# Masking left-out key blocks by a VectorE minimum instead of a TensorE bias product, in a hybrid attention block

## The edit

The bias product and its selector are gone. The table of kept blocks now holds 3e38 for kept and 0 for left out. It is written to DRAM and read back with each row spread over 64 partitions, which gives a bf16 mask tile of 128x512 for every key tile; the tiles lie in the other key head's key and value buffers. After the exponential of a masked step VectorE takes the minimum of it and its mask tile, two steps after the score in the plan. The values follow five steps behind the scores (four before), with eight buffers `PX` (six before). The quarters run in the order 3, 4, 1, 2 for each key head, and the dense blocks beside them are placed anew: QA1 beside quarters 3 and 4 of the first key head and K1_V1 beside 1 and 2; ZA0 and then KB_VB for the second. The compressed units of the next quarter sit in the last three selected and window units of a quarter, instead of one in each unit behind a selected one. There are five accumulators in place of four.

```diff
@@ plan of stage A
-LA = 4
-NPX = 6
+LA = 5
+MUL_AT = 2
+NPX = 8
+def masked(s):
+    u = s.u
+    return u.br == 1 and u.Q >= 2 and mask_from(s) < s.hi
+
+def mask_from(s):
+    return s.lo + 128 if s.kt >= 4 * s.u.Q else s.lo
...
-    groups = [(k, Q) for k in range(2) for Q in range(NQG)]
+    groups = [(k, Q) for k in range(2) for Q in (2, 3, 0, 1)]
     longs, inside = [], {}
     for n in range(len(groups)):
-        for g, br in ((0, 2), (1, 2), (2, 2), (0, 1), (3, 2), (1, 1), (2, 1), (3, 1)):
+        for g, br in ((0, 2), (1, 2), (2, 2), (3, 2), (0, 1), (1, 1), (2, 1), (3, 1)):
             longs.append((n, g, br))
-    for i, (n, g, br) in enumerate(longs):
-        if br == 1 and n + 1 < len(groups):
-            inside[i + 1] = (n + 1, g, 0)
-    inside[0], inside[1] = (0, 2, 0), (0, 3, 0)
+    for n in range(len(groups) - 1):
+        inside[8 * n + 5] = [(n + 1, 0, 0)]
+        inside[8 * n + 6] = [(n + 1, 1, 0)]
+        inside[8 * n + 7] = [(n + 1, 2, 0), (n + 1, 3, 0)]
+    inside[0] = [(0, 2, 0), (0, 3, 0)]
...
+        u.acc = (4 * n + g) % 5
...
         if i < len(steps):
             o.add("s", steps[i])
+        if MUL_AT <= i < len(steps) + MUL_AT and steps[i - MUL_AT].masked:
+            o.add("mul", steps[i - MUL_AT])
...
-        _w = [v for v in AU if v.br == 1 and v.k == _u.k and v.Q == _u.Q and v.g == 0][0]
-        NBT_AT[_w.steps[0].f - 7] = _u
-        NBT_BY.add(_w.steps[0].f - 3)
         TOPK_AT[_u.steps[0].f + LA + 1] = _u
+        NBT_AT[_u.steps[0].f + LA + 6] = _u
+        NBT_BY.add(_u.steps[0].f + LA + 12)
...
-    merge(o, "attn_a", ASTEP, [(0, K1_STEP - 1, [(K1_V1, t) for t in range(NT)] + [(QA1, t) for t in range(NT)],
-                      {17: [("load", "w_kbvb")]}),
-                     (K1_STEP, NA + LA - 1, [(KB_VB, t) for t in range(NT)] + [(ZA0, t) for t in range(NT)],
-                      {0: [("load", "w_za0")], 17: [("load", "w_qb0")]})], LA)
+    merge(o, "attn_a", ASTEP, [(0, begins(0, 0) - 1, [(QA1, t) for t in range(NT)], {}),
+                               (begins(0, 0), K1_STEP - 1, [(K1_V1, t) for t in range(NT)],
+                                {1: [("load", "w_za0")]}),
+                               (K1_STEP, begins(1, 0) - 1, [(ZA0, t) for t in range(NT)],
+                                {1: [("load", "w_kbvb")]}),
+                               (begins(1, 0), NA + LA - 1, [(KB_VB, t) for t in range(NT)],
+                                {1: [("load", "w_qb0")]})], LA)
@@ SyncE: the table to DRAM, the mask tiles from it
+        elif it[0] == "nbt":
+            u = it[1]
+            e.wait_ge(p.act_selb, u.sel + 1)
+            e.dma_start(out=p.nb_d[u.sel], in_=p.SELB[0:32, Q_SEL[u.Q], :]).then_inc(p.d_nb, 16)
+        elif it[0] == "mask":
+
+            u = it[1]
+            e.wait_ge(p.d_nb, 16 * (u.sel + 1))
+            if u.sel == 0:
+                e.wait_ge(p.act_hb, NT)
+            elif u.sel == 2:
+                e.wait_ge(p.pe_pv, K1_STEP)
+            else:
+                e.wait_ge(p.dve_mul, max(s.mm for s in ASTEP if s.u.k == u.k and s.u.Q == u.Q - 1))
+            nk = 4 * u.Q + 3
+            for i in range(0, nk, 4):
+                n = min(4, nk - i)
+                kept = p.nb_d[u.sel].rearrange("(t e) q -> e t q", e=2)
+                for half in range(2):
+                    e.dma_start(out=p.MASK[u.k][64 * half:64 * half + 64, i:i + n, :],
+                                in_=bc_first(kept[half, i:i + n, :], 64)).then_inc(p.d_mk[i // 4], 16)
@@ TensorE: the scores and values
-            b0 = s.lo + 128 if s.kt >= 4 * u.Q else s.lo
-            biased = u.br == 1 and u.Q >= 2 and b0 < s.hi
-            if biased and s.first:
-                e.wait_ge(p.d_esel, 16)
-                e.wait_ge(p.act_selb, 2 * u.k + Q_SEL[u.Q] + 1)
             i = e.matmul(bank[:, s.lo:s.hi], lhsT=p.KA[u.k][:, u.br - 1, s.kt * 128:(s.kt + 1) * 128], rhs=qs,
-                         start=True, stop=not biased, skip_group_check=True)
-            if biased:
-                i = e.matmul(bank[:, b0:s.hi], lhsT=p.ESEL[:, s.kt * 128:(s.kt + 1) * 128],
-                             rhs=p.SELB[:, Q_SEL[u.Q], b0:s.hi], start=False, stop=True, skip_group_check=True)
+                         start=True, stop=True)
...
+        if s.masked:
+            e.wait_ge(p.dve_mul, s.mm)
@@ VectorE
-            e.tensor_scalar(out=p.NB[:, i, :], in0=p.SCO[:, i, :], scalar1=p.M8b[:, i, 7:8], scalar2=NEGBIG,
-                            op0=ALU.is_lt, op1=ALU.mult).then_inc(p.dve_nb, 1)
+            e.tensor_scalar(out=p.NB[:, i, :], in0=p.SCO[:, i, :], scalar1=p.M8b[:, i, 7:8], scalar2=KEEP,
+                            op0=ALU.is_ge, op1=ALU.mult).then_inc(p.dve_nb, 1)
...
+        if kind == "mul":
+
+            s = it[1]
+            c = slice(mask_from(s), s.hi)
+            px = p.PX[s.f % NPX][:, c]
+            e.wait_ge(p.act_p, s.f + 1)
+            e.wait_ge(p.d_mk[s.kt // 4], 32 * (s.u.k * (2 if s.kt < 12 else 1) + (Q_SEL[s.u.Q] if s.kt < 12 else 0) + 1))
+            e.tensor_tensor(out=px, in0=px, in1=p.MASK[s.u.k][:, s.kt, c], op=ALU.min).then_inc(p.dve_mul, 1)
```

More of the change, by code:

```diff
@@ L21 @@
 TINY = 1e-30
-NEGBIG = -30000.0
+KEEP = 3.0e38
 def flat(ap3):
@@ L31, in bc_mid, with bc_first @@
     return bass.AP(ap2d.tensor, ap2d.offset, [list(a[0]), [0, n]] + [list(x) for x in a[1:]])
+def bc_first(ap2d, n):
+    return bass.AP(ap2d.tensor, ap2d.offset, [[0, n]] + [list(x) for x in ap2d.ap])
 def bc_last(ap2d, n):
@@ L59, in _consts @@
     c["overlap"] = ovp.astype(bf)
[L60 to L63, removed]
     t = np.arange(S)[:, None]
@@ L252, in unit @@
             s.first, s.last = si == 0, si == len(sl) - 1
+            s.masked = masked(s)
             u.steps.append(s)
@@ L258, in plan_a @@
         st = unit(n, g, br, i % 2).steps
[L259 to L262, removed]
+        ins = inside.get(i, [])
+        for j in range(len(ins)):
+            m = len(st) * (j + 1) // (len(ins) + 1)
+            m0 = len(st) * j // (len(ins) + 1)
+            seq += st[m0:m] + unit(*ins[j], (i + 1) % 2).steps
+        seq += st[len(st) * len(ins) // (len(ins) + 1):]
     return units, seq
@@ L274, in plan_b @@
             s = Step()
-            s.u, s.first, s.last, s.mk = u, True, True, "band"
+            s.u, s.first, s.last, s.mk, s.masked = u, True, True, "band", False
             u.steps = [s]
@@ L288, in number @@
 def number(steps):
-    f = mp = fin = 0
+    f = mp = fin = mm = 0
     last_of_pair = {}
@@ L298, in number @@
         s.mp = mp
+        if s.masked:
+            mm += 1
+        s.mm = mm
         u = s.u
@@ L321, in merge @@
     bank = 2
-    search, bias, found = None, None, None
+    search, bias, found, spread, spread_at = None, None, None, None, None
     def left_out(u):
+        nonlocal spread, spread_at
+        spread, spread_at = u, i + 3
         free = bank if cur is None else 9 - bank
@@ L372, in merge @@
                 seg["credit"] = 0.0
+        if spread is not None and i == spread_at:
+            o.add("mask", spread)
+            spread = None
         if f0 + i in TOPK_AT:
             search = TOPK_AT[f0 + i]
-            found = i + 8
+            found = i + 3
         if search is not None and i == found:
@@ L403, with begins @@
     if _u.sel is not None:
-        _w = [v for v in AU if v.br == 1 and v.k == _u.k and v.Q == _u.Q and v.g == 0][0]
-        NBT_AT[_w.steps[0].f - 7] = _u
-        NBT_BY.add(_w.steps[0].f - 3)
         TOPK_AT[_u.steps[0].f + LA + 1] = _u
-K1_STEP = [s for s in ASTEP if s.u.k == 1 and s.u.br != 0][0].f
+        NBT_AT[_u.steps[0].f + LA + 6] = _u
+        NBT_BY.add(_u.steps[0].f + LA + 12)
+def begins(k, Q):
+    return [s for s in ASTEP if s.u.k == k and s.u.Q == Q and s.u.br != 0][0].f
+K1_STEP = begins(1, 2)
+MASKED = [max(s.mm for s in ASTEP if s.u.k == k) for k in range(2)]
 def plan_order():
@@ L445, in plan_order @@
             o.add("hid", 0)
-            o.add("load", "w3")
+            o.add("load", "w4")
         if t == 11:
             o.add("hid", 1)
-            o.add("load", "w4")
+            o.add("load", "w3")
         if t == 13:
@@ L500 @@
 R0, R1, QAW = "R0", "R1", "QAW"
-SPACE = {KC_KS_KW: R0, VC_VS_VW: R1, QA0: QAW, K1_V1: R0, QA1: R1, KB_VB: R0, ZA0: R1, QB0: R0, QB1: R1, ZA1: R0,
+SPACE = {KC_KS_KW: R0, VC_VS_VW: R1, QA0: QAW, QA1: R0, K1_V1: R1, ZA0: R0, KB_VB: R1, QB0: R0, QB1: R1, ZA1: R0,
          ZB0: R1, ZB1: R0}
@@ L530, in alloc @@
     p.overlap_d = din("overlap", [128, 32], BF16)
-    p.esel_d = din("esel", [128, S], BF16)
+    p.nb_d = nc.dram_tensor("kept", [4, 32, 512], BF16, kind="Internal").ap()
     p.selc_d = din("selc", [NT, 128, 64])
@@ L566, in alloc @@
     p.WO.append(p.R1[:].rearrange("p (k c) -> p k c", k=16))
+    p.MASK = [KV[1 - k][:, 0:7680].rearrange("p (t c) -> p t c", t=15) for k in range(2)]
     p.VB = sb("VB", [128, NT, 2, 65], BF16)
@@ L571, in alloc @@
```

(37 more changed lines are left out.)

## The computation

```python
h = rmsnorm(x)
qa, kc, vc, ks, vs, kw, vw, za, ga, qb, kb, vb, zb = split(h @ w_in)
# group A: 8 query heads of 128, 2 key heads of 128
o_cmp, p_cmp = compressed_attention(rope(qa), compress(rope(kc)), compress(vc))   # 127 compressed keys
idx = top16 of 32 key blocks of 64, scored from p_cmp summed over the 4 heads of a key head
o_sel = attention(qa, rope(ks), vs), causal, only the keys in the 16 blocks of idx
o_win = attention(qa, rope(kw), vw), causal, window 512
y_a = (g0 * o_cmp + g1 * o_sel + g2 * o_win) * silu(za)
# group B: 16 query heads of 64, 2 key heads, window 128, with sinks
y_b = attention(rope(qb), rope(kb), vb) * silu(zb)
out = rmsnorm(x + concat(y_a, y_b) @ w_out)
```

## The kernel as it stood

| | |
|---|---|
| measured time, median of 3 | 1312.44 us |
| profiled execution: span of the slowest core | 1307.0 us |
| spans of all cores | 1287.1 to 1307.0 us |
| TensorE busy | 1204.7 us, 92% |
| VectorE busy | 619.4 us, 47% |
| ScalarE busy | 526.4 us, 40% |
| GpSimd busy | 234.2 us, 18% |
| share of TensorE in the chain that ended last | 72% |

### Its profile

The page is one execution under the profiler, slowest core; times in us unless marked ns, Lnnn a source line. Parts: engine busy times, 40 slices in busy tenths (PEclk is TensorE's granted clock), DMA queues, the critical chain, the costliest instruction groups (busy, mean ns, idle before and its releaser), DMA issues.

```text
span 1307.0 us, 27806 instructions; the slowest of 8 cores (1287.1 to 1307.0 us)
## 1 busy us (share of the span) xinstructions
PE 1204.7 (92%) x8128; PEld 646.1 (49%) x8278; DVE 619.4 (47%) x1607; ACT 526.4 (40%) x950; POOL 234.2 (18%) x562
## 2 busy tenths in 40 slices
PE   2699999968999999898999999998999999999997
PEld 1345555535555555566555544544544444444443
DVE  1435534346654634655452265775644333434334
ACT  3656510135665555576666501535611112111121
POOL 0001000023231211433231101646600010000000
PEclk9899999979999999999999999999999999999999
DMA  7948165941113111310400155315152896443432
GB/s 164 220 138 210 49 103 111 118 75 25 28 29 62 30 26 24 81 28 20 86 18 17 18 113 97 57 35 86 28 99 41 137 177 226 181 156 134 166 124 97
DMA packets 116860, 118.79 MB, mean 91 GB/s; under 512 B 91376, under 2 KB 106096, under 8 KB 106992
## 3 DMA queue, kind: packets, MB, share of 16 engines
q1 hardware_dynamic: 105728, 80.08, 23.0%
q0 software_dynamic: 10992, 36.93, 17.1%
HBM read 118.26 MB, written 16.78 MB: 103 GB/s over the span
## 4 chain that ended last, share of the span: by engine, by line
PE 72%; DMA 13%; DVE 7%; issue 4%; ACT 2%; SPq 1%; DVEq 1%; POOL 0%; ACTq 0%; POOLq 0%
PE bk L900 24%; PE pvt L1053 16%; PE sc L900 12%; PE pvt L986 7%; PE sc L960 6%; DMA QYA<-kr 4%; DMA U<-kr 3%; PE sc L963 3%; DMA KV<-x 3%; DMA R<-w_big 1%; DMA KV<-kr 1%; PE pvt L925 1%; ACT px L1181 1%; PE pvt L1031 1%; PE pvt L882 1%
## 5 line engine op out<-in xcount | busy, mean ns | idle before, releaser
L900 PE MATMUL bk<-R,HT 128*128 128x512 bf16 (+1 forms) x1890 | 495.4, 367 | 16.5 <-DMA R<-w_big 5.8
L1181 ACT ACTIVATE px<-sc 128x512 bf16<-128x512 f32 (+4 forms) x576 | 284.2, 499 | 192.0 <-PE sc L960 86.7
L900 PEld LDWEIGHTS bk<-R,HT 128*128 128x128 bf16 x1952 | 181.9, 98 | 174.4 <-issue 32.7
L986 PE MATMUL pvt<-KV,px 128*128 128x129 bf16 x1648 | 183.9, 222 | 15.4 <-DVE U L1319 11.9
L900 PE MATMUL sc<-R,HT 128*128 128x512 bf16 x838 | 192.0, 381 | 4.4 <-DVE tb L1282 2.9
L986 PEld LDWEIGHTS pvt<-KV,px 128*128 128x128 bf16 x1648 | 132.6, 98 | 111.1 <-issue 24.2
L960 PE MATMUL sc<-QYA,KV 128*128 128x512 bf16 (+3 forms) x515 | 168.2, 327 | 4.9 <-ACT px L1181 3.8
L900 PEld LDWEIGHTS sc<-R,HT 128*128 128x128 bf16 x864 | 84.0, 98 | 101.3 <-issue 5.7
L857 POOL TENSOR_SCALAR_AFFINE_SELECT px<-px 128x128 bf16<-128x128 bf16 x256 | 78.4, 309 | 239.9 <-ACT px L1181 236.3
L1254 DVE TENSOR_TENSOR kr<-ta,tb 128x512 bf16<-128x512 f32 (+2 forms) x128 | 72.3, 575 | 44.0 <-DVE tb L1250 21.9
L1245 DVE TENSOR_TENSOR ta<-bk,rt 128x512 f32<-128x512 f32 (+2 forms) x80 | 44.6, 558 | 98.5 <-PE bk L900 91.3
(11 more groups left out here) (155 smaller groups left out, 1283.0 us busy)
## 6 DMA issues: line engine op xcount, KB each, us to landing
R<-w_big POOLq DMA_DIRECT2D x20, 1024.0 KB, 12.4
KV<-x SPq DMA_DIRECT2D x19, 1024.0 KB, 7.1
R<-x SPq DMA_DIRECT2D x8, 1024.0 KB, 4.9
out<-KV SPq DMA_DIRECT2D x8, 1024.0 KB, 3.9
out<-R SPq DMA_DIRECT2D x7, 1024.0 KB, 3.8
rt<-ropeA SPq DMA_DIRECT2D x64, 96.0 KB, 2.5
HT<-w_out POOLq DMA_DIRECT2D x6, 1024.0 KB, 13.8
QYA<-x SPq DMA_DIRECT2D x5, 1024.0 KB, 7.1
```

The lines of the kernel that those rows point to most:

```text
L900: i = e.matmul(p.BK[b.bank][:, 0:b.w], lhsT=p.HT[:, kc, b.tt * 128:(b.tt + 1) * 128], rhs=w_[:, kc, :], start=(kc == 0), stop=(kc == 15))
L986: i = e.matmul(bank[:, (c % 2) * 256:(c % 2) * 256 + vv.shape[-1]], lhsT=px[0:rows, c * 128:(c + 1) * 128], rhs=vv, start=u.clear[half], s ...
L1181: e.activation(out=p.PX[s.f % NPX][0:rows, s.lo:s.hi], in_=p.BK[s.f % 2][0:rows, s.lo:s.hi], func=ACTF.Exp, scale=1.0 / math.sqrt(128.0)). ...
```

## Expected

The prediction took TensorE to bound the selected branch of quarters 3 and 4: 1312.4 - 40 (bias products) + 8 (waits) + 3 (first masks) = 1283 us, with 1268 to 1304 us eight times in ten.

## Measured

New time over old: 0.9931, so faster.

The changed kernel takes 1304.32 us (median of 6, lowest 1302.46) beside 1312.89 us for the kernel before: a ratio of 0.9931, 95% interval 0.9912 to 0.995. It is faster by 0.7%, about 9 us, where 29 us had been forecast.

What follows compares the result with a forecast made beforehand.

Steps and rivals of the forecast that it cites:

- TensorE is the limit, and 40 us come off it: Selected branch, query quarters 3 and 4: TensorE bounds; removing 208 bias products takes 40 us off the end.
- The order of the quarters and the placement of the dense blocks count as nothing: New quarter order thins dense work beside long units and packs it beside short ones; counted as nothing.
- A two-byte minimum takes about half of the 704 ns of a four-byte sum: Masked steps on VectorE: each minimum on two-byte data expected at about half of 704 ns, allowed 350 to 700 ns.
- VectorE as a whole still fits: Masked stretch of each key head: VectorE's work comes to 90 to 122 of 104 us, fitting in the cheaper case.
- the cheap case: Minimums at 350 ns: 32 us per stretch, with 58 us of other VectorE work 90 of 104 us.
- The rival, a full VectorE and a slower kernel: Minimums at 704 ns make VectorE the limit: 36 of 40 us gone, 15 us waits, about 1324 us; slower 0.07.
- 3 us for the first masks: First mask tiles go to DRAM and back within some 36 steps; charged 3 us.
- 8 us for waits on late minimums: Rope blocks ahead of minimums in VectorE's queue delay the values, three steps (about 2.1 us) behind; charged 8 us in all.

## Looking back

### Why the prediction was right about the direction and wrong about the size

The main cause of the small gain: taking the bias product off TensorE is worth 43 us on the end, and the minimums that replace it, with their mask tiles, give 31 of them back, because they sit in VectorE's queue behind other work with too little lead before the value matmuls. In the profile of the changed kernel the values wait for minimums 32 times, 25.3 us in all.

| kernel | ratio to the kernel before | 95% interval |
|---|---|---|
| the change | 0.9931 | 0.9912 to 0.995 |
| the change with the bias product, no minimums | 1.0025 | 1.0007 to 1.0043 |
| the change with neither | 0.9698 | 0.9659 to 0.9736 |
| kernel before with neither | 0.9719 | 0.9671 to 0.9767 |
| the change, values six steps behind | 0.984 | 0.9808 to 0.9872 |
| the change, minimums over 64 columns | 0.9868 | 0.984 to 0.9895 |
| the change, no mask transfers | 0.9887 | 0.985 to 0.9924 |

In us of 1312: order, placement, lead and buffers +3, bias product -43, minimums and masks +31 (25 without the transfers, 6 for them), together -9.

- **TensorE is the limit, and 40 us come off it: right.** With the order of the change, the kernel with the bias product takes 1313.99 us and without it 1271.14 us. ScalarE and the two score banks did not take up what was spared.
- **The order of the quarters and the placement of the dense blocks count as nothing: nearly right, in part by luck.** With the bias product kept, they cost 3 us together with the longer lead and the buffers (ratio 1.0025). Two effects offset each other in that: the stage of group A's attention became 5 us longer by the median core (482.6 us beside 477.6), while the slowest core came nearer to the others, as told below.
- **A two-byte minimum takes about half of the 704 ns of a four-byte sum: nearly right.** It took 419 ns by the median, 428 ns by the mean at full width between 390 and 490 us, which is 0.6 of the sum and at the cheap end of the 350 to 700 ns allowed for. By the Trainium skill, "VectorE: DVE Perf Modes", § The perf-mode tier table, a tensor-tensor operation runs at the double rate on bf16 in SBUF and at the single rate on fp32. The trace agrees in the direction, with 428 ns beside 692 in the same stretch, but at 512 columns that is a factor of 1.6 and not 2.
- **VectorE as a whole still fits: right.** The forecast had 90 us of work for it in the cheap case, in a masked stretch that should shrink from 124 to 104 us. The work was 93.13 us, but the stretch (305 to 430 us) took 125. The rival, a full VectorE and a slower kernel, did not come about (its terms add up to 1323 us, where it said 1324).
- **3 us for the first masks: low.** Minimums waited 5.5 us for their transfers, in three places, and without the transfers the kernel took 1298.16 us, 6 us less by the ratio.
- **8 us for waits on late minimums: this is the step that failed.** The mechanism was named (VectorE works in order, and a rope block ahead of a minimum delays the values), and its size was off by a factor of three. Without the transfers, which have a term of their own, the minimums still cost 25 us on the end (ratios 0.9887 and 0.9698), and 20.0 us of waits for them stand in that trace. No row and no sum stood behind the 8 us. The lead, from a minimum's place in the plan to the values that need it, was counted as three steps, 2.1 us, and all of it was given to what stands ahead in the queue. A step is indeed about 0.7 us where nothing waits (0.66 us from one score to the next, at 316.56 and 317.22 us), but the minimum takes 0.42 us of the lead itself and the releases between the engines take some as well, so at most 1.7 us are left. A rope block was priced by three of its four instructions, 1.5 us; it takes 2.28 us (313.39 to 315.67 us). The end of a unit was not priced; it takes 1.67 us (316.26 to 317.93 us). In a stretch where VectorE is busy for 67 to 75% these often stand next to each other, or in front of two or three minimums that have come due together. For the second key head blocks that apply gates take the place of rope blocks, and VectorE even stands idle ahead of one of them, 1.30 us until ScalarE is done at 620 us, with three minimums behind it.

What makes the minimums late was tried from three sides. With one more step of lead (values six steps behind the scores, minimums unchanged, the same eight buffers) the kernel took 1291.12 us, 12 us less, and the waits for minimums fell to 10.4 us with VectorE as busy as before. With minimums over 64 columns, 192 ns each, it took 1295.65 us, 8 us less, and 17 us of such waits were left. Without transfers, 6 us less. Even the longer lead leaves the kernel 19 us above the one with neither minimums nor masks (ratios 0.984 and 0.9698). So the lead is the largest lever of the three, and VectorE's total work is not the main thing. The intervals of the first two overlap (0.9808 to 0.9872 and 0.984 to 0.9895), but the stage of the median core puts them in the same order: 475.5 us in the change, 461.6 with the longer lead, 467.0 with narrow minimums, 469.5 without transfers. The three were not tried together, so whether they add up is open.

The waits do not account for the whole by themselves. By the median core the stage of group A's attention is 33 us longer with minimums and masks than without (475.5 us beside 442.4). 25 us of that is idle time of TensorE, all of it waits for minimums. The other 8 us are busy time for the same matmuls: one that nothing follows at once counts for up to 379 ns instead of 218.

One thing stays open. By the median core the stage got only 2 us shorter (477.6 to 475.5 us), while the time, that of the slowest core, fell by 9. A part of this is that the cores became more even. Over the executions that the ratios count, the slowest core lay 11 to 12 us above the mean of the eight in the kernel before, and 7.8 us in the change. With the new order and the bias product it was 8.4 us, so this came with the new plan and not with the minimums. In the profile before, three of the four cores that begin the stage late, at 260 us rather than 250, had stages of 478.5 to 485.5 us, with a wait of 4.7 to 10.5 us for VectorE at the start; after, all stages lie between 473.2 and 478.4. Which part of the new plan does it was not tried.

### What to carry to other kernels

Work moved from a full engine to a half-busy one is paid for mainly by where it stands in that engine's queue, and less by the busy share. Before moving it, write down the lead from producer to consumer, take off the producer's time, the releases and the moved operation's own time, and compare the rest with the longest run of work that can stand ahead of it, with the waits inside that run; if the rest is shorter, lengthen the lead first (one step more gave 12 us here, with no buffer more). And price such a move in its parts, with the old work left out and nothing put in: the two kernels without masking show what there is to win, 37 to 40 us, and the rest is what the new mechanism costs.

### What was not expected of the hardware

A minimum cut from 453 columns on average to 64 still takes 192 ns, nearly half of the 419 ns of the full one. Narrower operations therefore help a crowded queue less than their columns say. And a minimum of a tile with itself took as long as one with a second tile: 418 and 419 ns by the median.

Busy time of TensorE is not a measure of its work when it is made to stop: the same 3,340 matmuls showed 413.02 us without minimums and 420.88 us with them.
